# VectorE and ScalarE without a wait after each instruction, and first RWKV scores two groups at a time, in a two-layer hybrid inference step

**Profile.** One profiled execution on the slowest core, in us unless ns is written; L12 is line 12 of the kernel. 1 busy time (PEld: TensorE's weight loads), 2 busy tenths in 40 slices (PEclk: granted clock), 3 DMA queues, 4 the chain that ended last, 5 costly groups with the idle time before them and its releaser, 6 DMA issues.

```text
span 1951.0 us, 30919 instructions
## 1 busy us (share of the span) xinstructions
PE 1637.2 (84%) x11861; PEld 1380.7 (71%) x11861; DVE 934.4 (48%) x1754; ACT 533.2 (27%) x922; POOL 38.0 (2%) x33
## 2 busy tenths in 40 slices
PE   4799884759998979999877998655899987999995
PEld 2599543348986479999827984332888944999995
DVE  1452455577665354422415427356766746353223
ACT  0333333442431121111104342335333302211102
POOL 0000000000000010000000000000000000100000
PEclk8799995769999989999987999858899998999997
DMA  7533450110001219999551344302000012599950
GB/s 232 165 109 108 141 168 6 45 42 2 6 2 32 87 44 291 295 297 296 154 178 44 98 130 153 106 1 87 1 2 6 2 31 87 161 295 298 290 188 33
DMA packets 193530, 229.69 MB, mean 118 GB/s; under 512 B 15320, under 2 KB 179040, under 8 KB 193248
## 3 DMA queue, kind: packets, MB, share of 16 engines
q1 hardware_dynamic: 191872, 221.79, 35.8%
q0 software_dynamic: 1072, 2.88, 0.5%
q10 hardware_dynamic: 432, 2.96, 0.4%
HBM read 224.72 MB, written 2.88 MB: 117 GB/s over the span
## 4 chain that ended last, share of the span: by engine, by line
PE 74%; DVE 15%; ACT 6%; issue 4%; SPq 1%; POOLq 0%; DMA 0%; ACTq 0%; DVEq 0%; POOL 0%
PE ps L623 61%; PE ps L627 4%; ACT ar_a L1768 4%; PE ps L629 4%; PE ps L628 4%; PE ps L635 1%; ACT ar_b_r L1768 1%; DVE ar_a L1506 1%; DVE ar_a L1439 1%; DVE ar_a L1473 1%; DVE ar_a L1438 1%; DVE h_t L1496 1%; DVE h_t L1508 1%; DVE ar_a L1507 1%; DVE sml L1487 1%
## 5 line engine op out<-in xcount | busy, mean ns | idle before, releaser
L623 PE MATMUL ps<-h_t,ring 128*128 128x128 f32 x2688 | 306.9, 275 | 5.1 <-ACT h_t L1768 5.1
L623 PEld LDWEIGHTS ps<-h_t,ring 128*128 128x128 f32 x2688 | 303.4, 192 | 5.5 <-issue 5.5
L623 PE MATMUL ps<-y_t,ring 128*128 128x128 f32 (+1 forms) x1600 | 243.0, 311 | 10.4 <-DVEq L1213 10.4
L623 PEld LDWEIGHTS ps<-y_t,ring 128*128 128x128 f32 x1600 | 203.4, 193 | 46.7 <-issue 14.7
L1768 ACT ACTIVATE ar_a<-ps 128x384 f32<-128x384 f32 (+4 forms) x178 | 85.3, 479 | 499.7 <-PE ps L623 418.7
L623 PE MATMUL ps<-ring,scond 128*2 128x256 f32 x768 | 180.8, 396 | 31.5 <-issue 12.6
L623 PEld LDWEIGHTS ps<-ring,scond 128*2 128x2 f32 x768 | 65.5, 88 | 138.6 <-issue 47.9
L1768 ACT ACTIVATE h_t<-ps 128x384 f32<-128x384 f32 (+1 forms) x180 | 89.2, 495 | 183.4 <-PE ps L623 183.1
L623 PE MATMUL ps<-h_t,ar_a 128*128 128x128 f32 x1152 | 138.4, 276 | 0.0
L1711 DVE TENSOR_TENSOR ar_a<-ps,ar_a 128x256 f32<-128x256 f32 x42 | 17.8, 424 | 246.8 <-ACT ar_a L1768 246.8
L623 PEld LDWEIGHTS ps<-h_t,ar_a 128*128 128x128 f32 x1152 | 133.1, 192 | 0.7
(11 more groups left out here) (292 smaller groups left out, 2229.3 us busy)
## 6 DMA issues: line engine op xcount, KB each, us to landing
ring<-in_moe_w SPq DMA_DIRECT2D x126, 1024.0 KB, 5.5
ring<-in_ada_w SPq DMA_DIRECT2D x48, 1024.0 KB, 5.3
ring<-in_w_in SPq DMA_DIRECT2D x24, 1024.0 KB, 5.6
ring<-in_w_out SPq DMA_DIRECT2D x8, 1024.0 KB, 5.0
cst<-shape_constants ACTq DMA_DIRECT2D x1, 1991.0 KB, 9.7
out<-ar_a POOLq DMA_DIRECT2D x3, 512.0 KB, 3.0
ar_a<-in_x_sample SPq DMA_DIRECT2D x1, 1024.0 KB
ring<-in_w_in SPq DMA_DIRECT2D x2, 512.0 KB, 4.0
```

The costliest lines, as they stand in the source:

```text
L623: return pe.matmul(out, lhsT, rhs, start=start, stop=stop)
```

**Starting point.**

- time, median of 3 runs: 1952.34 us (1952.21 to 1952.95)
- profiled execution: its time, its span: 1952.69 us, 1951.0 us
- busy: TensorE matmul, VectorE, ScalarE: 1637.2 us (84%), 934.4 us (48%), 533.2 us (27%)
- chain that ended last, by engine: PE 74%, DVE 15%, ACT 6%, issue 4%
- mean of a ScalarE copy of 128x384 f32 out of PSUM into `h_t`: 495 ns
- VectorE in the expert stage of layer 1 (720 to 945 us): busy 71.32 us while TensorE was busy 224.75 us

**Task.**

```python
def trunk_layer(x, cond, lp, ...):                 # 2 layers, D_MODEL = 1024, 128 context + 256 latent tokens
    mod = silu(cond) @ ada_w + ada_b
    h = rmsnorm(x, norm1_g) * (1 + sc1) + sh1
    parts = split(h @ w_in)
    y_ssd  = ssd_branch(...)                       # bidirectional Mamba-2, chunks of 128
    y_rwkv = rwkv_branch(...)                      # bidirectional RWKV-7, 6 heads x 64
    y_att  = diff_attn_branch(...)
    x = x + g1 * (concat([y_ssd, y_rwkv, y_att]) @ w_out)
    h = rmsnorm(x, norm2_g) * (1 + sc2) + sh2
    return x + g2 * hier_moe(h, lp)                # top 2 of 16 experts

def step(S, inp):                                  # RWKV-7, in both directions
    sa = einsum('bhvk,bhk->bhv', S, kk_t)
    S = S * w_t - sa * kka_t + v_t * k_t
    return S, einsum('bhvk,bhk->bhv', S, r_t)
```

**Patch.**

`go` issues an instruction and counts it on its semaphore but, unlike `do`, does not wait for it. It replaces `do` where the next instruction does not read what was written; where a later one does, a wait for the count stands before that one. In `unit_lower` the four operations of a group are issued for two groups at a time, so that the first two `LT` banks are read one after the other, and then the last two. Two extra semaphore increments (`nw_ready`, `mask_in`) go: their readers wait for the count of the instruction itself.

```diff
-pe.wait_ge(S["nw_ready"], 24 * s + 4 * (lv - 1) + g4 + 1)
+pe.wait_ge(S["emptied_v"], table[f"W{s}{lv}{g4}"].count)
...
+            def go(ins, name):
+                cnt[name] = cnt.get(name, 0) + 1
+                ins.then_inc(S[name], 1)
...
-                for c in range(KD):
-                    do(TTT(hv[:, c, :], x_t[:, c, :], rs[:, :], ALU.mult), "x_ready")
-                    do(TS(hv[:, c, 0:P], hv[:, c, 0:P], ...), "hc_ready")
+                for c in range(KD + 1):
+                    if c < KD:
+                        go(TTT(hv[:, c, :], x_t[:, c, :], rs[:, :], ALU.mult), "x_ready")
+                    if c > 0:
+                        v.wait_ge(S["x_ready"], c)
+                        go(TS(hv[:, c - 1, 0:P], hv[:, c - 1, 0:P], ...), "hc_ready")
...                                     # the same for the second norm (x2_ready, hc2_ready)
                 def unit_lower(s):
-                    for g4 in range(4):
-                        b = filled(f"LT{s}{g4}")[...]
-                        do(TTT(m_lt[:, g4], b, strict, ALU.mult), "emptied_v")
-                        do(TTT(m_lt[:, g4], m_lt[:, g4], idb, ALU.add))
-                        do(TTT(m_xt[:, g4], m_lt[:, g4], cc(...), ALU.mult))
-                        flip(m_x[:, g4], m_xt[:, g4], "x1_ready")
+                    for pair in (0, 2):
+                        for g4 in (pair, pair + 1):
+                            b = filled(f"LT{s}{g4}")[...]
+                            go(TTT(m_lt[:, g4], b, strict, ALU.mult), "emptied_v")
+                        for g4 in (pair, pair + 1):
+                            v.wait_ge(S["emptied_v"], table[f"LT{s}{g4}"].count)
+                            go(TTT(m_lt[:, g4], m_lt[:, g4], idb, ALU.add), "lt_ready")
+                        for g4 in (pair, pair + 1):
+                            v.wait_ge(S["lt_ready"], 4 * s + g4 + 1)
+                            go(TTT(m_xt[:, g4], m_lt[:, g4], cc(...), ALU.mult), "xt0_ready")
+                        for g4 in (pair, pair + 1):
+                            v.wait_ge(S["xt0_ready"], 4 * s + g4 + 1)
+                            flip(m_x[:, g4], m_xt[:, g4], "x1_ready")
...                                     # masked(): do -> go
-                            do(TTT(m_nw[:, g4], b[:, 0:384]..., mk, ALU.mult), "emptied_v")
-                            tell("nw_ready")
+                            go(TTT(m_nw[:, g4], b[:, 0:384]..., mk, ALU.mult), "emptied_v")
...                                     # VectorE: decay_in, decay_out, xw, y, rhs_b, nu_b, pick, hgt, ys_lo, last x_t: do -> go
...                                     # ScalarE: h, hi_in, bktok, h_t copies, ht_hi, hgt, ys_hi: do -> go
-                                do(act(dst[:, g4], b[:, 0:384]..., ACT.Copy), "emptied_a")
-                                tell("mask_in")
+                                go(act(dst[:, g4], b[:, 0:384]..., ACT.Copy), "emptied_a")
```

More of the change, by code:

```diff
@@ L420, in build @@
                  "lam_pre lam_exp qk_sq qk_rs qk_ready sc_max sc_exp w_ready o_ready att_done kk_sq kk_max kk_rs "
-                 "lora_ready decay_pre decay_exp f_ready nw_ready x1_ready xt_ready s0_ready rwkv_y bon_in gn_c gn_rs y_ready "
+                 "lora_ready decay_pre decay_exp f_ready x1_ready xt_ready s0_ready rwkv_y bon_in gn_c gn_rs y_ready "
                  "x2_ready h2_part h2_ready rt_pre rt_exp gate_ready out_free xin_in rwkv_st zx s_moe "
-                 "hc_ready hc2_ready kx_ready rho_ready hhi_in hlo_in hi_in lo_in mask_in l2_masked m1_masked m2_masked ht_hi ht_lo hot_ready pos_ready tab_ready pad_zero y_zero iota_in pick_ready gate_rows gp_ready hg_v stage_in hid_ready place_ready ys_hi tok_done sn_rs on_rs passed").split()
+                 "hc_ready hc2_ready kx_ready rho_ready lt_ready xt0_ready hhi_in hlo_in hi_in lo_in l2_masked m1_masked m2_masked ht_hi ht_lo hot_ready pos_ready tab_ready pad_zero y_zero iota_in pick_first pick_ready gate_rows gp_ready stage_in hid_ready place_ready ys_hi tok_done sn_rs on_rs passed").split()
         S = {n: ctx.enter_context(nc.semaphore(n)) for n in names}
@@ L1231, in _ @@
                 for c in range(KD):
-                    do(TTT(sq8[:, c, :], x_t[:, c, :], x_t[:, c, :], ALU.mult), "stats_sq")
+                    go(TTT(sq8[:, c, :], x_t[:, c, :], x_t[:, c, :], ALU.mult), "stats_sq")
                 b = filled("prmA")
@@ L1266, in _ @@
                 v.wait_ge(S["h_part"], 1)
-                for c in range(KD):
-                    do(TTT(hv[:, c, :], x_t[:, c, :], rs[:, :], ALU.mult), "x_ready")
-                    do(TS(hv[:, c, 0:P], hv[:, c, 0:P], gs[:, c, 1:2], mod[:, SH1 + c, 1:2], ALU.mult, ALU.add), "hc_ready")
+                for c in range(KD + 1):
[3 more added lines that the diff above has]
+                        v.wait_ge(S["x_ready"], c)
+                        go(TS(hv[:, c - 1, 0:P], hv[:, c - 1, 0:P], gs[:, c - 1, 1:2], mod[:, SH1 + c - 1, 1:2], ALU.mult, ALU.add), "hc_ready")
+                v.wait_ge(S["hc_ready"], KD)
                 v.wait_ge(S["hhi_in"], 1)
@@ L1277, in split_lo @@
                         v.wait_ge(S["hi_in"], 2 * n + hf + 1)
-                        do(TTT(wlo[hf], w[hf], whi[hf], ALU.subtract), "lo_in")
+                        go(TTT(wlo[hf], w[hf], whi[hf], ALU.subtract), "lo_in")
                 split_lo(0)
@@ L1323, in decay_in @@
                         u0 = 4 * q
-                        do(TTT(diff[:, u0:u0 + 4, :], b[:, :].rearrange("p (u t) -> p u t", u=4),
+                        go(TTT(diff[:, u0:u0 + 4, :], b[:, :].rearrange("p (u t) -> p u t", u=4),
                                bc3(csc[:, 0, t, u0:u0 + 4], 4, P), ALU.subtract), "csr_read")
                     for d in range(2):
+                        v.wait_ge(S["csr_read"], 3 * t + 2 + d)
                         nm = cc(C_NF if d == 0 else C_NB).unsqueeze(1).to_broadcast([P, 6, P])
                         dv = diff[:, 6 * d:6 * d + 6, :]
-                        do(STT(out=dv, in0=dv, scalar=0.0, in1=nm, op0=ALU.min, op1=ALU.add), "d_ready")
+                        go(STT(out=dv, in0=dv, scalar=0.0, in1=nm, op0=ALU.min, op1=ALU.add), "d_ready")
                 def decay_out(t):
@@ L1339, in decay_out @@
                             cb_ = conv[r, 4, TOF[t]:TOF[t] + P].unsqueeze(1).to_broadcast([64, 3, P])
-                            do(TTT(ecs[r, u, :], ecs[r, u, :], cb_, ALU.mult), "cd_ready")
+                            go(TTT(ecs[r, u, :], ecs[r, u, :], cb_, ALU.mult), "cd_ready")
                     v.wait_ge(S["e_ready"], 2 * t + 2)
@@ L1343, in decay_out @@
                         dv = diff[:, 6 * d:6 * d + 6, :]
-                        do(TTT(dv, dv, bc3(dts[:, t, 6 * d:6 * d + 6], 6, P), ALU.mult))
+                        (go, do)[d](TTT(dv, dv, bc3(dts[:, t, 6 * d:6 * d + 6], 6, P), ALU.mult), "v_chain")
                     do(TTT(gmat[:, :, :], diff[:, 0:6, :], diff[:, 6:12, :], ALU.add))
@@ L1349, in decay_out @@
                         do(TTT(gv, b[:, 0:P].unsqueeze(1).to_broadcast([P, 3, P]), gv, ALU.mult), "emptied_v")
+                    v.wait_ge(S["cd_ready"], 4 * t + 4)
                     tell("g_ready")
@@ L1374, in _ @@
                             xs = tok[:, t, 192 * gg:192 * gg + 192].rearrange("p (i v) -> p i v", i=3)
-                            do(TTT(xwt2[t % 2][:, gg, d], xs, bc3(wst[:, t, 6 * d + 3 * gg:6 * d + 3 * gg + 3], 3, 64), ALU.mult), "xw_ready")
+                            go(TTT(xwt2[t % 2][:, gg, d], xs, bc3(wst[:, t, 6 * d + 3 * gg:6 * d + 3 * gg + 3], 3, 64), ALU.mult), "xw_ready")
                 for t in range(TT - 2, TT):
@@ L1391, in _ @@
                         for n, (j, lo, hi) in enumerate(pieces):
-                            do(STT(out=yv[lo:hi, j, P * t:P * t + P], in0=conv[lo:hi, j, TOF[t]:TOF[t] + P], scalar=dcol[lo:hi, j:j + 1],
-                                   in1=b[lo:hi, P * j:P * j + P], op0=ALU.mult, op1=ALU.add), "emptied_v" if n == 1 else "v_chain")
+                            (go, do)[n](STT(out=yv[lo:hi, j, P * t:P * t + P], in0=conv[lo:hi, j, TOF[t]:TOF[t] + P], scalar=dcol[lo:hi, j:j + 1],
+                                            in1=b[lo:hi, P * j:P * j + P], op0=ALU.mult, op1=ALU.add), "emptied_v" if n == 1 else "v_chain")
+                v.wait_ge(S["v_chain"], cnt["v_chain"])
                 for j in range(NJ):
-                    do(TTT(yv[:, j, :], yv[:, j, :], zz[:, j, :], ALU.mult), "ssd_y")
+                    go(TTT(yv[:, j, :], yv[:, j, :], zz[:, j, :], ALU.mult), "ssd_y")
                 ada_later(8)
@@ L1494, in flip @@
                 def flip(dst, of, name):
-                    do(v.transpose(dst.rearrange("p i t -> p (i t)"), of.rearrange("p i t -> p (i t)")), name)
+                    go(v.transpose(dst.rearrange("p i t -> p (i t)"), of.rearrange("p i t -> p (i t)")), name)
                 def unit_lower(s):
-                    for g4 in range(4):
[L1501 to L1505, removed]
```

(79 more changed lines are left out.)

**Forecast.** At RWKV step starts TensorE waits for PSUM banks that VectorE's masking frees, 20.4 us in all. Bank release 12, ScalarE copies 3, norms 3 to 4 and the rest 3 sum to 21 us: 1931 us, range 1919 to 1941.

**After the run.** New time over old: 0.9782, so faster.

The changed kernel takes 1908.97 us (median of 4 runs, 1908.15 to 1911.21) against 1952.28 us before in the same comparison: the ratio is 0.9782, with a 95% interval of 0.9765 to 0.9799. That is 43.3 us less, twice the 21 us that were forecast, and outside the range. The profiled execution took 1909.15 us.

What follows compares the result with a forecast made beforehand.

Steps and rivals of the forecast that it cites:

- the clock, put at nothing: TensorE at the RWKV step starts: no term of the forecast has its granted clock in it.
- What a self-wait costs: In the norms, leaving it out gains 0.04 to 0.08 us for each of 16 instructions, at four places: 3 to 4 us.
- The bank release: At six RWKV step starts, pairs start the fourth masking 1.8 us earlier, self-waits perhaps 0.2 us more: 12 us.
- The term for the copies of ScalarE: Masked matrices copied out: perhaps half of the 0.59 against 0.49 us difference goes, some ten copies, 0.5 us a step: 3 us.
- The norms and the rest: Norms 3 to 4 us; SSD decays, merging of the experts' rows and gathers perhaps another 3 us.
- The 3 us for the SSD decays, the merging and the gathers: SSD decays, merging of the experts' rows and gathers may give another 3 us.
- The forecast for the doubling levels and the experts: Doubling levels and experts give nothing, since TensorE is busy there without a gap.
- The feared side effects: First group's later preparation holds the first level, or overlapping instructions slow at PSUM: about 1956 us; slower by over 0.2%, chance 0.02.

**Why the prediction was right in kind and wrong in size.**

The forecast was 1931 us (1919 to 1941), 21 us less; measured were 1908.97 us, 43.3 us less. The direction was right, and the place too: with only the starts of the six RWKV steps changed, the kernel took 1918.61 us, 32.7 us less than before.

**The main cause.** At the start of each RWKV step TensorE waited for VectorE to read the four banks of first scores out of PSUM. With that part alone put back (group by group, with self-waits), the changed kernel lost 24.1 us of its 43.3 (1933.10 us). By experiment 15.5 of the 24.1 us come from the order in which the banks are read, and 8.6 from VectorE's independent instructions overlapping (measured by putting only their self-waits back, 1917.55 us). Both numbers hold two things: the last bank comes 2.98 us earlier at each of six starts, 17.9 us, and TensorE no longer falls to half its clock behind its waits.

**The step that failed first: the clock, put at nothing.** The forecast counted 2.0 us for an earlier fourth bank and 0.5 us for ScalarE's copies at each step start, and took TensorE's own work as fixed. In the traces the six starts became 31.7 us shorter. The bank is 17.9 of them, and ScalarE's copies are 4.5 to 5.4 (by what putting them back did to the starts, with the old and with the new reading of the banks), so about 9 us are left for the clock; that is an estimate, by subtraction. At the third step TensorE waited twice for 1.84 us with transposes of 0.55 us between. Its granted clock was 1.00 before these waits, fell to 0.50 (1.2 GHz) in the second of them and came back some 7 us later. The matmuls for the masked matrices ran in that time, and 24 of their weight loads took 2.64 us against 1.49 in the changed kernel at full clock. The proof is the kernel with the old, slow first scores and idle matmuls in the waits of the second and third steps: the clock stayed at 1.00 there, the stretch from the first `L2` matmul to the first level fell from 7.20 to 5.57 us at the second step, and the time from 1933.10 to 1928.01 us. The Trainium skill, "TensorE: Matmul & The Clock Gate", section "HAM oscillation — how this bites in real kernels", describes waits for DMA behind which the next matmuls run on the slow clock. The traces agree in kind, with waits for VectorE: two of 1.84 us close together were followed by the fall here, one of 1.8 us at three places out of four, and one of 0.73 us at none.

**What a self-wait costs was set too low.** The forecast read the gap between the end of one VectorE instruction and the start of the next, 0.03 us, added a little, and took 0.04 to 0.08 us. Without the wait, independent instructions of 0.55 us start 0.47 us apart instead of 0.60: 0.13 us each, because the next one begins before the last one's recorded end. On ScalarE, copies out of PSUM of 0.49 us start 0.61 us apart with self-wait and extra increment, 0.52 with the self-wait alone, and 0.38 without either (two take 0.87 us together). The gap in a trace is therefore not the price of the wait. The Trainium skill, "Perfetto Trace Analysis", section "DVE / Act Engine Instruction (TENSOR_ADD, Activation, etc)", puts an instruction's recorded end at the acknowledged write, and lets the next begin its prefetch before; the traces agree, since the next start lies 0.08 us before the recorded end. "VectorE: DVE Perf Modes", section "The DRAIN you can't avoid", reports a measurement of the Trainium skill in which leaving out the semaphores between copies saves nothing, though it adds that an instruction that is not held starts earlier. Here leaving out the self-wait saves 0.13 of 0.60 us, and the measurement decides.

**The bank release** was put at 2.0 us a step start: 1.8 for the new order and 0.2 for the self-waits between. The order gave 1.80, as forecast (the fourth bank is done 5.93 us after the first read began instead of 7.73, with the self-waits kept). The missing self-waits gave 1.18 instead of 0.2 (4.75 instead of 5.93). TensorE follows this bank one for one. At six starts the term was 6 us too small.

**The term for the copies of ScalarE** was 3 us, half of 0.10 us on ten copies at six starts. With these copies alone put back, the trace shows the second step start 1.2 us longer, the third 1.5 us and the first not at all, 5.4 us in both layers: TensorE does wait for them, as forecast, and the term was about half of that. The time rose by only 1.4 us (1910.37 us), since TensorE's clock was better at the start of the experts; so small a difference is not clear of the scatter.

**The norms and the rest** were put at 6 to 7 us. Everything but the step starts brings 13.3 us (1937.28 us with both parts of the step starts put back), or about 11 us as what is left of 43.3 when the starts alone bring 32.7. In the first norm of a layer the chain from VectorE's first instruction to TensorE's start is 6.25 us instead of 8.31, which is 2.1 us, or 16 x 0.13. In the second norm VectorE gains nearly as much, but TensorE's 16 matmuls of the router then run without a gap from 648.93 to 655.78, the first 3 us of it at half clock, and become the limit; 0.7 us remain. The 3 us for the SSD decays, the merging and the gathers had no row behind them, and no run shows them alone. The forecast for the doubling levels and the experts, no gain, was right: TensorE is busy there throughout, and from a step's first level to the next step's first read the two kernels differ by less than 0.1 of 47 us.

**The feared side effects** hardly appeared. The first group's preparation ends 1.0 us later (3.38 us after the first read instead of 2.35), and the first level starts after 8.44 us at the earliest, so it is not held. The masking takes 544 ns (median) against 557 before. Two groups of ScalarE are slower, 24 copies of 128x512 (720 ns against 688) and 12 others (614 against 598), about 1 us of its time in all.

**What to carry to other kernels.**

Price a wait of TensorE by the granted clock behind it as well as by its own length, and look at the windows after each group of short waits: where shortening them keeps the clock up, it pays twice. A self-wait costs the overlap of two instructions, which a trace with self-waits everywhere cannot show; compare start to start with a place where none is, or measure one. Where several banks are to be released, issue the reads of the banks before the work that follows on them; here this was measured for pairs, not for all four at once.

**What the runs showed of the hardware that had not been expected.**

TensorE's clock answered to short waits: two of 1.84 us with 0.55 us of work between, and it was at 0.50 for about 7 us, although TensorE was busy for nearly all of that time; with matmuls of no use in the waits it did not fall. The same code with the same wait of 1.8 us was followed by the fall at three places and not at a fourth.

It also takes back gains at places that the change does not touch. The changed kernel at the start of its experts, and the kernel with ScalarE's old copies at the same point:

```profile
690.00:695.00 5.00, 2.56 (x20) 2.37 (x18) 2.82 (x2) 2.46 (x4) 3.71 (x2) 1.00 0.00 0
695.00:700.00 5.00, 4.80 (x28) 4.81 (x29) 0.00 (x0) 1.14 (x2) 2.47 (x1) 0.66 0.00 0
```
```profile
695.00:700.00 5.00, 2.36 (x19) 2.17 (x18) 2.81 (x2) 2.43 (x4) 4.03 (x2) 1.00 0.00 0
700.00:705.00 5.00, 5.00 (x45) 5.00 (x46) 0.00 (x0) 1.06 (x1) 2.16 (x1) 1.00 0.04 5
```

After the same half-idle stretch the clock fell to 0.66 of full speed in the first 5 us of the experts in the one and stayed at 1.00 in the other. In the chain of work the experts' unbroken run of matmuls took 227.02 us in both layers of the changed kernel and 225.39 in both of the one before. Over all eight kernels, it took 225.39 us in twelve of the sixteen layers and 226.8 to 227.0 in four, and two kernels had one of each. Why it falls in one and not in the other was not tried; differences of 2 to 3 us between kernels of this length may come from it.
